# Earlier loads and norms at the stage borders of a three-stage encoder step on eight cores

**Profile.** One profiled execution on the slowest core, in us unless ns is written; L12 is line 12 of the kernel. 1 busy time (PEld: TensorE's weight loads), 2 busy tenths in 40 slices (PEclk: granted clock), 3 DMA queues, 4 the chain that ended last, 5 costly groups with the idle time before them and its releaser, 6 DMA issues.

```text
span 3951.0 us, 60645 instructions; the slowest of 8 cores (3942.1 to 3951.0 us)
## 1 busy us (share of the span) xinstructions
PE 3611.5 (91%) x20595; PEld 1729.0 (44%) x20977; DVE 1438.1 (36%) x2581; ACT 1236.7 (31%) x2355; POOL 372.0 (9%) x732
## 2 busy tenths in 40 slices
PE   7999999999889798897778988979888999999998
PEld 3444444444344444444444444444444444444443
DVE  2222222222454544545345545454452222222222
ACT  3112211111443535345234344353532212222221
POOL 1032222221000000000100000000000000000000
PEclk9999999999999999999879999999999999999999
DMA  9687777784525142351953432414345111111110
GB/s 177 134 158 151 160 156 159 157 170 100 169 97 171 65 149 97 117 164 65 238 190 120 140 118 96 171 55 151 115 168 189 64 59 38 49 64 60 56 46 25
DMA packets 118507, 477.07 MB, mean 121 GB/s; under 512 B 21999, under 2 KB 22784, under 8 KB 88896
## 3 DMA queue, kind: packets, MB, share of 16 engines
q1 hardware_dynamic: 59520, 328.12, 25.4%
q0 software_dynamic: 58688, 145.04, 17.5%
HBM read 430.96 MB, written 101.97 MB: 135 GB/s over the span
## 4 chain that ended last, share of the span: by engine, by line
PE 75%; ACT 7%; DVE 6%; issue 6%; DMA 4%; POOL 1%; ACTq 0%; DVEq 0%; SPq 0%; POOLq 0%
PE ps L378 70%; ACT s_tmpa L968 2%; PE ps L963 2%; ACT s_Pb L971 2%; ACT s_xb L1106 1%; PE ps L1000 1%; DMA s_stg<-wms 1%; DVE s_oa L1114 1%; DMA s_wring<-wsc 1%; PE ps L412 1%; POOL s_gst L427 1%; ACT s_Sb L1081 1%; DVE s_op L1011 1%; DMA s_nr<-hB 1%; DMA wsc<-s_stg 1%
## 5 line engine op out<-in xcount | busy, mean ns | idle before, releaser
L378 PE MATMUL ps<-s_xnT,s_wring 128*128 128x512 bf16 (+1 forms) x2767 | 622.5, 366 | 78.3 <-DMA s_wring<-wsc 31.7
L378 PE MATMUL ps<-s_xnT,s_w2b 128*128 128x512 bf16 x2756 | 609.0, 380 | 5.0 <-DVE s_xnT L419 1.9
L378 PE MATMUL ps<-s_xnT,s_w1b 128*128 128x512 bf16 x2755 | 608.7, 380 | 3.3 <-issue 0.2
L601 DVE TENSOR_TENSOR s_gT<-ps,s_tmpf 128x512 bf16<-128x512 f32 x352 | 243.4, 691 | 950.4 <-PE ps L378 870.0
L599 ACT ACTIVATE s_tmpf<-ps 128x512 f32<-128x512 f32 x352 | 209.3, 595 | 1193.5 <-PE ps L378 1193.4
L378 PE MATMUL ps<-s_wring,s_xnT 128*128 128x512 bf16 (+1 forms) x1662 | 398.9, 386 | 32.9 <-DVE s_Pb L987 10.2
L378 PEld LDWEIGHTS ps<-s_xnT,s_w2b 128*128 128x128 bf16 x2816 | 274.4, 98 | 330.0 <-issue 3.9
L378 PEld LDWEIGHTS ps<-s_xnT,s_w1b 128*128 128x128 bf16 x2816 | 274.2, 98 | 328.2 <-issue 2.0
L378 PEld LDWEIGHTS ps<-s_xnT,s_wring 128*128 128x128 bf16 x2880 | 254.2, 101 | 360.3 <-issue 115.3
L378 PE MATMUL ps<-s_w1c,s_gT 128*128 128x512 bf16 x1374 | 309.1, 380 | 1.8
L378 PE MATMUL ps<-s_w2c,s_gT 128*128 128x512 bf16 x1375 | 307.4, 379 | 1.8 <-issue 0.2
(11 more groups left out here) (135 smaller groups left out, 3174.0 us busy)
## 6 DMA issues: line engine op xcount, KB each, us to landing
s_wring<-wsc SPq DMA_DIRECT2D x198, 1024.0 KB, 5.9
s_stg<-wms POOLq DMA_DIRECT2D x88, 256.0 KB, 6.0
wsc<-s_stg POOLq DMA_DIRECT2D x88, 256.0 KB, 4.6
s_stg<-w2s POOLq DMA_DIRECT2D x66, 256.0 KB, 5.6
w2b<-s_stg POOLq DMA_DIRECT2D x66, 256.0 KB, 4.7
s_rring<-xp SPq DMA_DIRECT2D x32, 512.0 KB, 11.9
hA<-s_rring SPq DMA_DIRECT2D x32, 512.0 KB, 9.1
s_hb<-hA SPq DMA_DIRECT2D x8, 2048.0 KB, 13.2
```

Of the source, the lines that this page charges most:

```text
L378: ins = e.matmul(out_ap, lhsT=l, rhs=r, start=(start and i == 0), stop=(stop and i == n - 1))
L601: S.op("dve", (lambda e, b=bu_, tb=tb, j=j, T=T: e.tensor_tensor(out=gT[:, j, 0:T], in0=bank(b)[:, 0:T], in1=tmpf[:, tb, 0:T], op=ALU.mult ...
```

**Old kernel.**

| what | value |
|---|---|
| time, median of 3 | 3957.68 us (3955.97 to 3961.81) |
| profiled execution: its own time | 3952.54 us |
| profiled execution: span of the slowest core | 3951.0 us (all cores 3942.1 to 3951.0) |
| TensorE busy | 3611.5 us, 91% of the span |
| VectorE, ScalarE, GpSimd busy | 1438.1, 1236.7, 372.0 us |
| share of TensorE in the chain that ended last | 75% |
| idle of TensorE before products on a ring slot, and the part that a ring fetch ended | 78.3 us, 31.7 us |
| mean granted TensorE clock | 0.975 to 0.977 of full speed |

**Reference program.**

```python
# per core: hp (2, 2048, 1024), hs (64, 1024); D_MODEL = 1024, D_FF = 2816
h = x + 0.5 * swiglu_ffn(rms_norm(x, norm_ffn1), w_ffn1_in, w_ffn1_out)
n = rms_norm(h, norm_mix)
q_a, k_a, v_a, r_a, f_a, q_b, k_b, v_b, g_a, g_b = split_projection(n, w_in)   # 8208 columns
o_a, s_new = gla_branch(q_a, k_a, v_a, r_a, f_a, ...)      # gated linear attention, 4 heads
o_b = band_attention(q_b, k_b, v_b, attn_rel_bias)         # 16 heads, own chunk + 8 before it
mixed = sigmoid(g_a) * (o_a @ w_branch_gla) + sigmoid(g_b) * (o_b @ w_branch_att)
h = h + mixed @ w_out
h = h + 0.5 * swiglu_ffn(rms_norm(h, norm_ffn2), w_ffn2_in, w_ffn2_out)
y = rms_norm(h, norm_final)
# also returned: the newest keys and values, and the GLA state
```

**Modification.** Four places are touched. (1) At the start, the load of `gains` is issued ahead of the rows, the load of the first weight block waits for the second row block, the square sums of all five row blocks are recorded up front, and VectorE in place of ScalarE scales the rows of the first tile. (2) At the border from pass 1 to the mixer, the first three ring slots and the bias table are fetched, and the table's exponentials taken, within the last tile's first output half; before, these came after the last tile's row stores. (3) At the border from the mixer to pass 3, the fetches of the first two row blocks and their norms are stepped from within the last tile's second `merge`, ahead of part of the pass 3 weights, with their squares' by-product written to `xb`; the other two follow in the output projection with all four transposes. (4) In the second output half of the very last tile, the sample rows come first, and then each row block is finished (products, add, final norm, store) before the next one.

```diff
--- before.py
+++ after.py
@@ -350,16 +350,19 @@
         prompts = [Tile("p", q_, t_) for q_ in range(NSEQ) for t_ in range(NT)]
         sample = Tile("s", 0, 0)
 
-        def getw(parts):
-            i = ws.taken
-            assert MIX_BLOCKS[i % NMIX] == parts, (i, parts)
-            while ws.issued < min(NMIX * len(order2), i + LOOKAHEAD + 1):
+        def ring_fill(upto):
+            while ws.issued < upto:
                 j = ws.issued
                 slot = j % NSLOT
                 jb = j % NMIX
                 S.op("sp", (lambda e, slot=slot, jb=jb: e.dma_start(out=ring[:, slot, :], in_=wsc[jb])),
                      reads=[("wsc", jb, q_) for q_ in range(4)], writes=[("wring", slot)], dma=True)
                 ws.issued += 1
+
+        def getw(parts):
+            i = ws.taken
+            assert MIX_BLOCKS[i % NMIX] == parts, (i, parts)
+            ring_fill(min(NMIX * len(order2), i + LOOKAHEAD + 1))
             ws.taken += 1
             slot = i % NSLOT
             return ring[:, slot, :].rearrange("p (k n) -> p k n", k=8), ("wring", slot)
@@ -432,7 +435,12 @@
             S.op("act", lambda e: e.activation(out=junk_ap, in_=src_ap, func=AF.Square, accum_out=gst[:TP, col:col + 1]),
                  reads=[key], writes=[junk_key, ("gst", col)])
 
-        def scaled(src_ap, key, TP, s, col):
+        def scaled(src_ap, key, TP, s, col, eng="act"):
+            if eng == "dve":
+                S.op("dve", lambda e: e.tensor_scalar(out=xb[:TP, s % 2, :], in0=src_ap, scalar1=gst[:TP, col:col + 1], scalar2=None,
+                                                      op0=ALU.mult),
+                     reads=[key, ("gst", col)], writes=[("xb", s % 2)])
+                return
             S.op("act", lambda e: e.activation(out=xb[:TP, s % 2, :], in_=src_ap, func=AF.Copy, scale=gst[:TP, col:col + 1]),
                  reads=[key, ("gst", col)], writes=[("xb", s % 2)])
 
@@ -443,13 +451,13 @@
         order1 = list(prompts)
         order2 = prompts[:NT] + [sample] + prompts[NT:]
 
-        def load1(i):
+        def load1(i, behind=()):
             if i < 11:
                 d_, s_, key = w1b[i], w1s[i].rearrange("p (k n) -> p k n", k=8), "w1b%d" % i
             else:
                 nj = OUT_CHUNKS[i - 11][2]
                 d_, s_, key = w1c[i - 11], w1s[i][:, 0:nj * 512].rearrange("p (k n) -> p k n", k=nj), "w1c%d" % (i - 11)
-            S.op("pool", lambda e: e.dma_start(out=d_[:, :, :], in_=s_), writes=[key], dma=True)
+            S.op("pool", lambda e: e.dma_start(out=d_[:, :, :], in_=s_), reads=list(behind), writes=[key], dma=True)
 
         def casts():
             todo = [(wms, wsc, j, q_, ("wsc", j, q_)) for j in range(NMIX) for q_ in range(4)]
@@ -506,7 +514,7 @@
 
             def scale(self, a):
                 tl, s, u = a
-                scaled(*self.rows(a), tl.TP, u, NCOL + 2 * u + 1)
+                scaled(*self.rows(a), tl.TP, u, NCOL + 2 * u + 1, "dve" if tl is self.home else "act")
 
             def turn(self, a, pool):
                 tl, s, u = a
@@ -522,11 +530,10 @@
                     for a in us:
                         self.fetch(a)
                     yield
-                    for a in us[:2]:
+                    for a in us:
                         self.stats(a)
-                    yield
-                    for a in us[:2]:
-                        self.scale(a)
+                        if a in us[:2]:
+                            self.scale(a)
                     yield
                     return
                 for a in us[:3]:
@@ -548,12 +555,12 @@
                     self.turn(a, pool)
                     yield
                     if i + 2 < len(us):
-                        if i + 2 >= 3 or tl is self.home:
+                        if i + 2 >= 3 and tl is not self.home:
                             self.stats(us[i + 2])
                         self.scale(us[i + 2])
                     yield
 
-        def ffn_pass(ps_, tiles, nm, wb, wbn, wc, wcn, finish, finish_s, bg, last_turn):
+        def ffn_pass(ps_, tiles, nm, wb, wbn, wc, wcn, finish, finish_s, bg, last_turn, last_rows=None):
             pending = []
             for n, tl in enumerate(tiles):
                 T, NS, TP = tl.T, tl.NS, tl.TP
@@ -616,24 +623,33 @@
                 turns = nm.late(nxt) if nxt is not None else last_turn()
                 for half in range(2):
                     banks = [ps_alloc("B" if half == 0 else "A") for _ in range(NS)]
-                    for jb in range(3):
+
+                    def out_mm(jb, s, half=half, banks=banks):
                         ci = half * 3 + jb
                         _, j0, nj = OUT_CHUNKS[ci]
-                        for s in range(NS):
-                            mmgroup(bank(banks[s])[:TP, :],
-                                    [(gT[:, j0 + jj, s * 128:s * 128 + TP], wc[ci][:, jj, :]) for jj in range(nj)],
-                                    [("gT", j0 + jj) for jj in range(nj)] + [wcn + str(ci)], [("ps", banks[s])],
-                                    start=(jb == 0), stop=(jb == 2))
-                            if half == 0:
-                                next(turns, None)
-                    if half == 0:
-                        for _ in turns:
-                            pass
-                    for s in range(NS):
+                        mmgroup(bank(banks[s])[:TP, :],
+                                [(gT[:, j0 + jj, s * 128:s * 128 + TP], wc[ci][:, jj, :]) for jj in range(nj)],
+                                [("gT", j0 + jj) for jj in range(nj)] + [wcn + str(ci)], [("ps", banks[s])],
+                                start=(jb == 0), stop=(jb == 2))
+
+                    def out_add(s, half=half, banks=banks):
                         rv = rring[:TP, s, half * 512:(half + 1) * 512]
-                        S.op("dve", (lambda e, rv=rv, b=banks[s], TP=TP: e.scalar_tensor_tensor(
+                        S.op("dve", (lambda e, b=banks[s]: e.scalar_tensor_tensor(
                             out=rv, in0=bank(b)[:TP, :], scalar=0.5, in1=rv, op0=ALU.mult, op1=ALU.add)),
                             reads=[("ps", banks[s]), ("rring", s)], writes=[("rring", s)])
+
+                    closing = last_rows is not None and nxt is None and half == 1
+                    if not closing:
+                        for jb in range(3):
+                            for s in range(NS):
+                                out_mm(jb, s)
+                                if half == 0:
+                                    next(turns, None)
+                        if half == 0:
+                            for _ in turns:
+                                pass
+                        for s in range(NS):
+                            out_add(s)
                     if ride:
                         b = ps_alloc("A" if half == 0 else "B")
                         mmgroup(bank(b)[:64, :], [(gs_[:, OUT_CHUNKS[ci][1] + jj, :], wc[ci][:, jj, :])
@@ -644,6 +660,17 @@
                             out=rv, in0=bank(b)[:64, :], scalar=0.5, in1=rv, op0=ALU.mult, op1=ALU.add)),
                             reads=[("ps", b), rk], writes=[rk])
                         finish_s.done(half)
+                    if closing:
+                        for f in (finish_s.todo() if ride else []):
+                            f()
+                        for s in range(NS):
+                            for jb in range(3):
+                                out_mm(jb, s)
+                            out_add(s)
+                            for f in last_rows(tl, s):
+                                f()
+                if closing:
+                    return
                 pending = finish(tl) + (finish_s.todo() if ride else [])
             while pending:
                 pending.pop(0)()
@@ -651,10 +678,10 @@
 
         norm1 = Norm(1, lambda tl: tl.x, "x", 0, rider=prompts[0], home=prompts[0])
         first = norm1.early(prompts[0])
+        S.op("sp", lambda e: e.dma_start(out=gains[:], in_=gains_d), writes=["gains"], dma=True)
         next(first)
-        S.op("sp", lambda e: e.dma_start(out=gains[:], in_=gains_d), writes=["gains"], dma=True)
         S.op("sp", lambda e: e.dma_start(out=CMASKT[:], in_=consts_d[:, 3, :]), writes=["cmask"], dma=True)
-        load1(0)
+        load1(0, [("rring", 1)])
         for _ in first:
             pass
         load1(1)
@@ -710,15 +737,24 @@
 
         def into2():
             h_load(0)
+            S.enter("wring")
+            ring_fill(NSLOT)
+            S.enter("biasT")
+            S.op("sp", lambda e: e.dma_start(out=biasT[:], in_=biasT_d), writes=["biasT"], dma=True)
+            S.op("sp", lambda e: e.dma_start(out=cbs[:], in_=cb_d), writes=["cbs"], dma=True)
             h_stats(0)
             yield from h_turns(0, "A")
+            S.op("dve", lambda e: e.tensor_scalar(out=cbs[:], in0=cbs[:], scalar1=-1.0, scalar2=None, op0=ALU.mult), reads=["cbs"], writes=["cbs"])
```

(52 more changed lines are left out.)

**Effect.** Change in run time: -0.91%.

| | before | after |
|---|---|---|
| time, median of 4 | 3959.22 us (3955.97 to 3961.81) | 3922.0 us (3919.42 to 3928.36) |
| profiled execution, span of the slowest core | 3951.0 us | 3922.0 us |
| profiled execution, mean span of the eight cores | 3946.9 us | 3913.9 us |
| mean granted TensorE clock of the cores | 0.975 to 0.977 | 0.979 to 0.982 |

The ratio is 0.9909, with a 95% interval of 0.9892 to 0.9926: 37.2 us or 0.9% faster (the interval is 29 to 43 us), 3 us above the forecast of 3919.

The account below looks back on a forecast made before the run. TensorE, busy 91% of the span, was taken to bound the kernel; filling four holes gives 20 + 11 + 4 + 6.5 = 41.5 us, less 2.5 for ScalarE's held gate work: 3919 us, range 3907 to 3933.

Parts of the forecast that it names:

- the border from the first FFN pass to the mixer: Between pass 1 and the mixer: with three ring slots filled during the last tile, nearly all idle and slow start goes, 20 us.
- The end: After TensorE's last product: one row block's add, norm and store, about 11.5 us, replace four and the sample's, 6.5 us gained.
- the start: Before the first products: rows alone land sooner and VectorE shares the scaling, 4 us gained.
- the border from the mixer to the second FFN pass: Ahead of pass 3: two row blocks normed before the mixer's products end, two still delaying the start, 11 us gained.
- two brakes: At the start: VectorE now has ten operations in a row and the weights come later, holding the gain to 4 us.
- The 2.5 us for ScalarE: In the branch product: ScalarE's gate work is held behind the norm, 2.5 us given back from the sum of 41.5.
- The 11 us: At the border to pass 3: the gain taken out of a hole of about 17 us.
- the ground given for the 6 us that stay: At the border to pass 3: the last two row blocks, fetched only when the branch product frees room, still delay the start.
- The way to the other side: ScalarE waits in the branch product for two 20.5 us fetches, first tile's weights 14.7 us late: 3987 us; slower 0.02.

**Why the prediction was right.**

**What was right.** TensorE's work did not change (busy 3608.7 us, 3611.5 before) and bounds the kernel; the change only fills holes at its start, its end and the two borders between stages. The forecast of 3919 us was met with 3922.0 (3959.22 before), and the range of 3907 to 3933 holds it. Half of the gain is the border from the first FFN pass to the mixer: there the fetches of the ring's three weight slots and of the bias table had stood in the sync queue behind the last tile's row stores, while the DMA engines were 8 to 11% busy for 53 us. Fetched ahead, the hole between the two stages fell from 17.96 to 1.83 us, and the products behind it ran at full clock from the first, 10.0 us in place of 12.3: 18.4 us, forecast 20. With only this part in the kernel, the same two numbers came out, and the first mixer tile took 208.5 us in place of 226.3. That is the main cause of the measured gain: 18.4 of the 33.0 us by which the mean span of the cores fell.

The end was also met: the last row block's add, square, scale and store alone stand behind TensorE's last product in place of four blocks and the sample's: 11.7 us in place of 18.3, forecast 6.5 and measured 6.6. With the old ending put back the tail was 18.3 us again.

**Where sizes were off, and luck.** Two terms were wrong and nearly cancelled: the start gave 3.8 us more than forecast and the border from the mixer to the second FFN pass 4.9 less. The four places gave 36.4 us by the stretches, against 39 forecast; scatter elsewhere took 3.4 of them, and the medians of the slowest core fell 4.2 us more than the mean span. That the total came within 3 us is in part luck.

The start was forecast at 4 us and gave 7.8: the first FFN product moved from 30.3 to 22.5 us. The forecast held it down by two brakes, VectorE's ten operations in a row and the later weights. The first was mis-sized: VectorE is through at 20.6 us on core 0, and on all eight cores the weight block, not the norms, comes last, and the product then waits 1.8 to 3.2 us for it. With the load of the first weight block no longer held behind the rows the product started at 26.8 us, so the load order is worth 4.3 us; with ScalarE scaling the rows again it started at 24.8, so VectorE's share is worth 2.3 us (each taken away alone; the two need not add up to 7.8). On core 0 a row block lands after 6.8 us with the change, after 13.5 before, and after 13.1 with only the weight load put back beside the rows. The Trainium skill, DMA: Bandwidth & Descriptors, "Queues, rings and completion order", says that each DMA engine takes turns between the queues that have work for it. The runs agree in effect: rows from the sync queue took 13.1 us in place of 6.8 when weights from GpSimd's queue were loaded at the same time.

The border from the mixer to the second FFN pass was forecast at 11 us, less 2.5 for gate work held up on ScalarE, so 8.5. It gave 3.6: 3.9 lost in the second branch product, 5.0 won between the output projection's first product and the second pass, 2.5 won in that pass, whose first products run at full clock now. With this part alone put back, the three stretches together took 3.2 us more. The 2.5 us for ScalarE were the right mechanism and too small (3.9). The 11 us, taken out of a hole that was read rightly (about 17 us; 16.4 measured), came out as 7.5, and the ground given for the 6 us that stay was wrong: that the last two row blocks are fetched only when their room comes free. With seven of the eight early weight blocks of the second pass issued behind the row fetches, the last two fetches were issued at the same point, 1.6 us ahead of the output projection, into the same room, and left a hole of 0.9 us where there had been 6.5; the stretch took 16.7 us in place of 23.4. What holds the rows is the 1 MB weight blocks that are under way ahead of them: the median fetch of a row block (512 KB) took 6.4 us without them, 13.4 with the change and 19.2 before. The DMA engines have no time to spare here. This is how three windows around the border, 90 us in all, read with the change, core 4 (TensorE, its weight loads, VectorE, ScalarE, GpSimd, granted clock, DMA share, GB/s):

```profile
2900.00:2930.00 30.00, 26.37 (x125) 11.56 (x122) 12.79 (x21) 8.21 (x13) 2.33 (x5) 1.00 0.99 328
2930.00:2957.00 27.00, 18.77 (x105) 9.20 (x103) 11.14 (x14) 5.08 (x7) 2.64 (x6) 0.87 0.97 342
2957.00:2990.00 33.00, 33.00 (x155) 14.97 (x153) 6.91 (x10) 6.66 (x10) 1.07 (x2) 1.00 0.97 317
```

For 90 us the engines are 97 to 99% busy. So a new order mostly chooses who waits. With ScalarE's squares and scalings moved later in the branch product that product got its 4 us back, and the next stretch lost 4.5. With the weights behind the rows the 10.6 us won up to the second pass (3.9 in the branch product, 6.7 behind it) shrank to 2.7 net, since the next tile's rows then took 24.5 us to land, and ScalarE was late with a silu (the FFN's activation), which left TensorE idle for 4.9 us. The Trainium skill, DMA: Bandwidth & Descriptors, "Queues, rings and completion order", says that each DMA engine consumes a queue's descriptors in ring order; the runs agree with it, since a row fetch of the sync queue got faster or slower with what stood ahead of it in that queue, but they do not tell a fetch's place in the queue from the load on the engines.

**The way to the other side** that the prediction named, ScalarE waiting in the branch product for two fetches of 20.5 us and the first tile's weights 14.7 us late, did not come about. The fetches cost that product 3.9 us in the mean; the first FFN pass took 952.7 us from its first product on, against 952.5, so it never ran short of weights for long.

**Open.** The rest of the mixer took 3.2 us more in the profile after. 1.8 us of it is the sample tile, which spread over 12 us between cores in one execution. Two kernels with the same mixer code took 0.7 us less and 1.5 us more than the kernel before for the same stretch, so no run ties it to the change. The first FFN pass took 952 to 961 us on single cores of several variants. The traces show the reason, and it is not the change: near 255 us TensorE stands for up to 5.4 us before transposes of the second tile's rows, and the granted clock is at its lower level for the next 3 to 7 us. On core 1 of the kernel with ScalarE scaling again, their scaling waits for the row's factor from GpSimd, which had stood until 254.1 us at a DMA wait of its own work on the mixer's weights. The kernel before has the same hole on one core (2.1 us). Why it differs so much from core to core was not measured.

**What to carry to other kernels.**

At the border of two stages, ask of each transfer which queue it stands in and what is ahead of it; moving three weight fetches and a table ahead of stores that nobody waits for yet was half of the gain, and the tiles behind took what they had taken within 1 us. Before you count on a hole to close by moving a load, read the DMA share around it: where it was 0.08 to 0.11 the whole move was a gain, and where it was 0.97 to 0.99 for 90 us most of each wait came back at the next consumer. And when TensorE waits for a tanh or a silu, look at what stands ahead of it on ScalarE: here it was the square of a late row block, and moving the square moved the wait and won nothing (1003.4 us against 1002.8 for the three stretches), because the fetch was the cause.

**What the runs showed of the hardware.**

A hole costs more than its length. After the hole of 16.7 us ahead of the mixer 16 matmuls took 5.87 us where 3.63 is usual, and after the holes ahead of the second FFN pass 49 took 12.22 where 10.74 is usual; with the holes gone or shorter both came back, 2.3 and 2.5 us in the mean of the cores. The granted clock was 0.67 from 983 to 1002 us and 0.88 from 1002 to 1020 in the kernel before, and 1.00 there (976 to 1000 us) with the change. The Trainium skill, TensorE: Matmul & The Clock Gate, "Part 1: The HAM clock gate", says that the engine is throttled when idle, at 1.2 GHz in place of 2.4, and that activity releases it. The trace agrees: these shares are means of stretches at the two levels, and at the other border too the granted clock was 0.72 from 2960 to 2990 us in the kernel before, 0.87 from 2930 to 2957 with the change, and 1.00 in the windows next to them.

A fetch takes as long as the work ahead of it. A row block of 512 KB landed after 9.4, 14.1, 20.5 and 24.5 us in three kernels, with weight blocks of 1 MB ahead of it and the DMA engines 97 to 100% busy, and after 6.4 us in the median where the weight blocks came behind it.
